# Decoder layer on one core: x loaded two tiles ahead, copies held until weights are in, a fixed first group of experts, a last stage with a buffer for every tile

## The chip, the cores and the metric

The program runs on one core of one Trainium2 chip. The core has TensorE (PE, matmuls), VectorE (DVE), ScalarE (ACT), GpSimd (POOL) and SyncE (SP), which here only issues transfers. SP, ACT and POOL each have a DMA queue; 16 DMA engines serve all of them. The metric is the device time of one execution in microseconds (us).

## The reference, cut to what matters

One step of a hybrid decoder layer in fp32, with 1024 prompt tokens and 8 requests of 8 new tokens (1088 tokens, 9 tiles of 128, the last of 64 rows).

```python
h = RMSNorm(x); p = h @ w_in            # 1024 -> 192 (q) + 128 (kv) + 32 (rope) + 3 * 512
o_A = latent attention (causal for the prompt; a paged cache of 8192 for the requests)
o_B = dilated sliding-window attention, three patterns merged
x += concat(RMSNorm(o_A), RMSNorm(o_B)) @ w_out
x += routed_experts(RMSNorm(x))         # 32 SwiGLU experts, each token goes to 2
y = RMSNorm(x)                          # final norm
# further outputs: new cache rows, and each request's window of 2048 rows shifted by 8
```

## The kernel before

The program is seven stages, one after the other, each a block that ends in a barrier and in clearing its semaphores (`program`, L2429): `project`, `attend_prompt`, `attend_latent`, `attend_window`, `mix_and_route`, `experts`, `combine`. There is no scheduler: each engine's program is written by hand, and semaphores join them.

`project` (L148) walks over the 9 tiles. For a tile, SP loads x and the rotary angles; ACT and DVE make the normalised `a_xn` (statistic L331, product with `g_mix` L334); PE transposes it and multiplies by `w_in` (L411), whose columns come in four blocks; then come the small norms with `g_q` and `g_kv` (the latents), the rotary key (`a_kr_t`, L371) and the matmuls with `w_uq`, `w_uk` and `w_uv`. On PE the transposes of the next tile stand ahead of this tile's `w_uq` matmuls (L425). SP's queue first issues tile 0's x, all gains and weights (L238 to L245), and then, in a loop, x of tile i + 1 when `a_xn` of tile i is done, and the stores of the tile. POOL's queue holds 64 copies of the requests' windows (`shift_window`, L140; 1020 KB each, from memory to memory), eight per tile, each batch let go by the tile's first projection. At the end SP loads the first pairs of heads for the prompt's attention.

`attend_prompt` (L486) starts with DVE writing zeros into the unused 32 partitions of eight buffers (L690, L691), before PE's first scores.

At the end of `attend_window` SP issues the loads of the next stage's weights and then of tile 0's o and x (`load_mix_weights`, L1114). `mix_and_route` (L1366) runs over the 9 tiles: norm of o, transposes (L1501), `w_out` (L1541), second norm, router; SP loads o and x of the next tile and stores `x_mid` and `h_ffn`. After the last tile a plan is made, mainly by DVE: tokens of each expert are counted, the experts are sorted by their counts, and each assignment gets a place. The fullest expert goes to blocks of 128 (the late blocks); the others stand in 8 groups of four (the last of three), each expert having a strip of 32 rows in each of 3 passes (2 in the last two groups: `PASSES`). What exceeds an expert's rows goes to late blocks too. `ex_token` and `ex_goal` (L1830, L1831) are the lists of rows to gather and to scatter to. SP then reads the first group's numbers and loads its `w_gate` (8 loads of 1 MB).

`experts` (L1835): POOL gathers the rows of a pass into three buffers that are `mix_w_out`'s space (L1941) and scatters results (L1948); PE transposes the rows (L1997) and runs gate, up (L2023) and down (L2048). One buffer each for gate/up and down weights: 8 loads of 1 MB per matrix and group, two groups of loads in flight. Then a loop over the late blocks (L2092 to L2114), whose number is known only at run time; its gather (L1974) is issued in that loop.

`combine` (L2230): per tile y = two gathered rows by their gates plus x, then the final norm. There are two buffers of each; SP loads x and the two parts of y for a tile when DVE is done with the tile before the last (`summed`), ACT's queue stores.

## Time and profile before

| what | value |
|---|---|
| time, median of 3 runs (lowest, highest) | 1918.81 us (1916.45, 1929.32) |
| the profiled execution, its span | 1922.03 us, 1920.2 us |
| mean granted clock of PE | 0.917 |
| PE busy; DVE; ACT; POOL | 81%; 29%; 22%; 12% |
| moved by DMA | 513.61 MB |

A row of a timeline reads: start in us, duration in us, engine, line, operation, output<-inputs, shape, how many in a row (x8), and in brackets how long the engine had been idle and what ended it (`<-`). PE is a matmul, PEld a weight load. In the table of windows "PEclk" is the granted clock of TensorE as a share of full speed.

### The profile page before, as it was taken

Reading aid. Unit: us, or ns where it says so; the run is one execution under the profiler, and the core shown is the slowest. Engines: PE = TensorE matmul, PEld = TensorE weight load, DVE = VectorE, ACT = ScalarE, POOL = GpSimd, SP = SyncE. Lnnn points to the kernel's source line nnn. Section 1 sums busy time; section 2 is a strip of 40 time slices with the busy share of each in tenths; the row PEclk is TensorE's granted clock in tenths of the full one; section 3 lists DMA queues with packets and bytes.
Section 4 is the critical chain, followed back from the end, with each engine's and each line's share of the span. In section 5 each row is a group of like instructions: output and inputs, shape, how many; then the busy total and the mean of one; then the engine's idle time right before and its main releaser. Section 6 shows DMA issues by size and latency. Waiting matters only on the chain. (4 is left out here: it accounts for less than half of the span.)

```text
span 1920.2 us, 28826 instructions
## 1 busy us (share of the span) xinstructions
PE 1563.5 (81%) x11257; PEld 770.7 (40%) x11257; DVE 563.4 (29%) x1698; ACT 419.5 (22%) x893; POOL 227.8 (12%) x280
## 2 busy tenths in 40 slices
PE   6699999699988788787455899659999999989730
PEld 3345444355544365555233455433333333322210
DVE  0222222266666412323222355520011001000016
ACT  1112112155555412222011243200010010000012
POOL 0000100000000076763000000010010011010000
PEclk9799999899999969999677899769999999999875
DMA  9599999712322099996699223198999999999638
GB/s 337 194 303 293 304 312 293 171 28 66 110 88 72 23 340 334 356 339 225 244 413 388 94 97 121 55 406 348 408 401 419 412 405 407 413 406 424 250 128 271
DMA packets 136677, 513.61 MB, mean 267 GB/s; under 512 B 24808, under 2 KB 65448, under 8 KB 106152
## 3 DMA queue, kind: packets, MB, share of 16 engines
q1 hardware_dynamic: 110664, 340.88, 47.2%
q0 software_dynamic: 23520, 166.48, 24.4%
q10 hardware_dynamic: 2384, 4.72, 0.7%
q8 instruction: 78, 1.28, 0.3%
q14 instruction: 31, 0.25, 0.0%
HBM read 462.91 MB, written 116.23 MB: 302 GB/s over the span
## 5 line engine op out<-in xcount | busy, mean ns | idle before, releaser
L411 PE MATMUL a_bank<-a_w_in,a_x_t 128*128 128x512 f32 (+1 forms) x576 | 232.2, 564 | 8.0 <-DVE a_x_t L343 5.9
L852 POOL DMA_INDIRECT lat_turned_pages<-cache_blocks,lat_block_index x128 | 121.3, 947 | 404.5 <-DVE lat_row_index L1014 365.8
L2023 PE MATMUL ex_up_bank<-ex_matrix,ex_x_t 128*32 128x512 f32 x1376 | 158.7, 605 | 9.6 <-DMA ex_matrix<-w_up 9.6
L411 PEld LDWEIGHTS a_bank<-a_w_in,a_x_t 128*128 128x128 f32 x576 | 109.6, 192 | 125.4 <-issue 100.0
L2023 PE MATMUL ex_gate_bank<-ex_matrix,ex_x_t 128*32 128x512 f32 x1376 | 153.5, 595 | 0.0
L1541 PE MATMUL mix_bank<-mix_w_out,mix_o_t 128*128 128x512 f32 x288 | 128.3, 604 | 1.8 <-DVE mix_o_t L1718 1.0
L655 ACT ACTIVATE b_scores<-b_scores,b_low 128x256 f32<-128x256 f32 (+7 forms) x128 | 99.1, 775 | 121.1 <-DVE b_low L706 120.5
L913 PE MATMUL lat_sum_bank<-lat_rows,lat_probs_t 128*64 128x128 f32 x1024 | 69.5, 285 | 37.2 <-DVE lat_probs_t L1041 34.3
L607 PE MATMUL b_turn<-ident,b_scores 128*128 128x128 f32 x576 | 86.5, 280 | 15.6 <-ACT b_probs_t L664 10.9
L2048 PE MATMUL ex_gate_bank<-ex_matrix,ex_hidden_t 128*32 128x512 f32 x688 | 92.1, 595 | 2.2 <-DVE ex_hidden_t L2187 0.8
L2023 PEld LDWEIGHTS ex_up_bank<-ex_matrix,ex_x_t 128*32 128x32 f32 x1376 | 44.8, 112 | 117.4 <-issue 102.9
L2048 PE MATMUL ex_up_bank<-ex_matrix,ex_hidden_t 128*32 128x512 f32 x688 | 91.6, 592 | 0.0
L607 PEld LDWEIGHTS b_turn<-ident,b_scores 128*128 128x128 f32 x576 | 63.7, 141 | 58.7 <-issue 43.7
L2023 PEld LDWEIGHTS ex_gate_bank<-ex_matrix,ex_x_t 128*32 128x32 f32 x1376 | 44.5, 110 | 104.2 <-issue 102.5
L587 PE MATMUL b_scorebank<-b_k_t,b_q_t 128*128 128x512 f32 (+3 forms) x192 | 71.2, 507 | 14.9 <-DVE b_k_t L691 14.7
L1541 PEld LDWEIGHTS mix_bank<-mix_w_out,mix_o_t 128*128 128x128 f32 x288 | 55.0, 193 | 68.5 <-issue 66.1
L892 PE MATMUL lat_score_bank<-lat_turned_pages,lat_q_blocks 32*64 32x512 f32 x1280 | 77.5, 621 | 5.2 <-ACT lat_probs L978 4.9
L1948 POOL DMA_INDIRECT expert_rows<-mix_w_out,ex_goal x22 | 21.2, 964 | 473.7 <-DVE mix_w_out L2193 409.2
L622 PE MATMUL b_sum<-b_probs_t,b_v 128*64 128x512 f32 (+3 forms) x384 | 75.4, 501 | 1.0
L913 PEld LDWEIGHTS lat_sum_bank<-lat_rows,lat_probs_t 128*64 128x64 f32 x1024 | 57.7, 141 | 45.7 <-issue 38.8
L2178 DVE TENSOR_TENSOR mix_w_out<-mix_w_out,ex_up_bank 128x512 f32<-128x512 f32 x8 | 5.5, 686 | 220.0 <-PE ex_up_bank L2023 220.0
L1224 PE MATMUL win_score_bank<-win_k_t,win_q_now 128*16 128x512 f32 (+1 forms) x192 | 33.1, 853 | 44.7 <-DMA win_k_t<-k_sw_t 44.7
(367 smaller groups left out, 1848.6 us busy)
## 6 DMA issues: line engine op xcount, KB each, us to landing
ex_matrix<-w_gate SPq DMA_DIRECT2D x62, 1024.0 KB, 13.5
ex_matrix<-w_up SPq DMA_DIRECT2D x62, 1024.0 KB, 15.9
ex_matrix<-w_down SPq DMA_DIRECT2D x62, 1024.0 KB, 15.1
sw_v_new<-state_sw_v POOLq DMA_DIRECT2D x32, 1020.0 KB, 15.2
sw_k_new<-state_sw_k POOLq DMA_DIRECT2D x32, 1020.0 KB, 17.9
win_k_t<-window_k_t SPq DMA_DIRECT2D x8, 2560.0 KB, 16.1
win_v<-window_v SPq DMA_DIRECT2D x8, 2560.0 KB
com_y<-expert_rows SPq DMA_DIRECT2D x16, 512.0 KB, 7.3
```

The lines of the kernel that those rows point to most:

```text
L411: last = mm(proj[n][:, 0:width], x_t[:, k, :], w_in[:, k, c0:c0 + width], start=(k == 0), stop=(k == KC - 1))
L587: last = mm(score_bank[h][:, c:c + w], q_t[u][h][:, at], k_t[u][h][:, c:c + w], start=True, stop=True)
L607: last = transpose(turn[h][:, (k - 4 * j) * P:(k - 4 * j + 1) * P], scores[h][s % 2][:, k * P:(k + 1) * P], ident[:, :])
L622: last = mm(sum_bank[h * 64:(h + 1) * 64, q0:512], v[u][:, k, h * 64:(h + 1) * 64], probs_t[h][g % 2][:, k, q0:512], start=(k == 0), stop= ...
L655: nc.scalar.activation(scores[h][s % 2][:, 0:width], scores[h][s % 2][:, 0:width], ACT.Exp, bias=low[h][:, s % 16:s % 16 + 1], accum_out=t ...
L852: gp.indirect_dma_start(out=turned_pages[s][b][:, d, :, :].rearrange("p a n -> p (a n)"), out_offset=None, in_=t["cache_blocks"], in_offse ...
L892: last = mm(score_bank[half(b), j * 512:(j + 1) * 512], q_blocks[strip, 2 * i + b, cb, :], turned_pages[s][b][strip, :, cb, :], start=(cb ...
L913: last = mm(sum_bank[half(b), 0:KV_LORA], probs_t[:, a, half(b)], rows[s][b][:, a * KV_LORA:(a + 1) * KV_LORA], start=(a == 0), stop=(a == ...
L1224: last = mm(score_bank[strip(c), c0:c0 + width], q_now[u][:, c, :], k_t[u][:, c, c0:c0 + width], start=True, stop=True)
L1541: last = mm(mixed_bank[:, cols], o_t[:, k, :], w_out[:, k, cols], start=(k == 0), stop=(k == KC - 1))
L2023: last = mm(banks[p][strip(j), :], x_t[p][:, k, strip(j)], chunk(m, j, k, 0), start=(k == 0), stop=(k == KC - 1))
L2048: last = mm(bank[strip(j), :], hidden_t[p][:, k, strip(j)], chunk(m, j, k, cols), start=(k == 0), stop=(k == FC - 1))
```

## The change

- In `project`, x of tile 1 is loaded after the second block of `w_in` columns, and each later x two tiles ahead. `g_mix` has a semaphore of its own; the latents' gains are waited for where they are used. POOL first writes the zeros that DVE wrote at the start of `attend_prompt`, then waits until the last weights are in, and then starts its copies as before.
- `load_mix_weights` issues o and x of tile 0 first.
- The first group of experts is always experts 0 to 3, with 96 rows each. Their 8 loads of `w_gate` are issued by SP at the very start of `mix_and_route`. The plan sorts the other 28, and has a few more operations. POOL gathers the first group's rows within `mix_and_route`, once the tokens are known.
- In `experts`, the late loop's first gather is issued ahead of group 7's scatters, and each loop step gathers for the next (one more gather than is used).
- In `combine`, every tile has buffers of its own for x and y; the space of the mix and expert stages is freed before. SP loads y, both parts in one transfer, and stores the results; ACT's queue loads x and the final gain. The gates are read in place.

```diff
@@ -57,10 +57,11 @@
+FIXED = STRIPS
-SLOT_BLOCKS = STRIP_BLOCKS + LATE_BLOCKS
+SLOT_BLOCKS = STRIP_BLOCKS + LATE_BLOCKS + 1
@@ -233,8 +234,11 @@
             load_angles(0)
-            sp.dma_start(g_mix[:, :], row_broadcast(t["norm_mix"])).then_inc(gain_in, 16)
+            sp.dma_start(g_mix[:, :], row_broadcast(t["norm_mix"])).then_inc(mix_gain_in, 16)
             for n, (c0, width) in enumerate(COLUMNS):
+                if n == 2:
+                    wait(xn_done, 1)
+                    load_x(P)
                 sp.dma_start(w_in[:, :, c0:c0 + width], t["w_in"].rearrange("(k p) n -> p k n", p=P)[:, :, c0:c0 + width]).then_inc(columns_in[n], 16)
@@ -244,13 +248,16 @@
-            @stepped(sp, TILES - 1)
+            @stepped(sp, TILES - 2)
-                wait(xn_done, i + 1)
-                load_x(i * P + P)
+                wait(xn_done, i + 2)
+                load_x(i * P + 2 * P)
+            store(TILES - 1, (TILES - 2) * P)
+            wait(q_rotated, TILES - 1)
+            load_angles((TILES - 1) * P)
@@ -263,6 +270,8 @@
         def _(gp):
+            t["pairs"].clear(nc.gpsimd)
+            gp.wait_ge(weights_in, 16 * N_W)
             for n in range(2 * DEC_BATCH * SHIFT_PARTS):
@@ -329,7 +338,7 @@
-                dve.wait_ge(gain_in, 16 * 3)
+                dve.wait_ge(mix_gain_in, 16)
@@ -349,6 +358,7 @@
+                dve.wait_ge(gain_in, 16 * 2)
@@ -454,7 +464,14 @@
-        self.shared_in = sem("shared_in")
+        self.shared_in, self.padded = sem("shared_in"), sem("padded")
+
+    def clear(self, eng):
+
+        for u in range(2):
+            for h in range(2):
+                eng.memset(self.q_t[u][h][QK:P, :], 0.0).then_inc(self.padded, 1)
+                eng.memset(self.k_t[u][h][QK:P, :], 0.0).then_inc(self.padded, 1)
@@ -685,11 +702,6 @@
-                for u in range(2):
-                    for h in range(2):
-                        v_.memset(q_t[u][h][QK:P, :], 0.0).then_inc(padded, 1)
-                        v_.memset(k_t[u][h][QK:P, :], 0.0).then_inc(padded, 1)
-
@@ -1106,21 +1118,21 @@
+    sp.dma_start(m.o[:, :], t["o_cat"][0:P, :]).then_inc(m.o_in, 16)
+    sp.dma_start(m.x[:, :], t["x_all"][0:P, :]).then_inc(m.x_in, 16)
-    sp.dma_start(m.o[:, :], t["o_cat"][0:P, :]).then_inc(m.o_in, 16)
-    sp.dma_start(m.x[:, :], t["x_all"][0:P, :]).then_inc(m.x_in, 16)
@@ -1347,11 +1359,20 @@
+        self.gathered = [nc.alloc_semaphore(f"ex_gathered{p}") for p in range(3)]
+    def gather(self, gp, t, n, p):
+
+        gp.indirect_dma_start(out=t["mix"].w_out[:, p, :], out_offset=None, in_=t["h_ffn"],
+                              in_offset=bass.IndirectOffsetOnAxis(ap=self.token[:, n:n + 1], axis=0)).then_inc(self.gathered[p], 16)
+
-        return [sp.value_load(self.order[0:1, 1 + STRIPS * g + j:2 + STRIPS * g + j], min_val=0, max_val=EXPERTS - 1) for j in range(EXPERTS_IN[g])]
+        if g == 0:
+            return range(FIXED)
+        first = 1 + STRIPS * (g - 1)
+        return [sp.value_load(self.order[0:1, first + j:first + j + 1], min_val=0, max_val=EXPERTS - 1) for j in range(EXPERTS_IN[g])]
@@ -1458,6 +1481,9 @@
+
+                for half in range(2):
+                    t["expert"].load_half(sp, t, 0, half, t["expert"].experts_of(sp, 0))
@@ -1485,10 +1511,6 @@
-                sp.wait_ge(order_kept, 1)
-                first_group = t["expert"].experts_of(sp, 0)
-                for half in range(2):
-                    t["expert"].load_half(sp, t, 0, half, first_group)
@@ -1765,23 +1787,28 @@
+                v_.tensor_scalar(key_row[:, 0:FIXED], iota[:, 0:FIXED], -1.0, -1e5, ALU.mult, ALU.add)
+                plan(v_.tensor_scalar(key_col[:, :], key_col[:, :], sorted_col, fixed_key, ALU.mult, ALU.add))
...
+                v_.tensor_scalar(table[:, 0:1], base[:, :], sorted_col, None, ALU.mult)
+                v_.tensor_scalar(table[:, 1:2], within[:, :], sorted_col, fixed_row, ALU.mult, ALU.add)
+                plan(v_.tensor_scalar(table[:, 2:3], room[:, :], sorted_col, fixed_room, ALU.mult, ALU.add))
@@ -1827,8 +1854,15 @@
-                v_.tensor_copy(t["expert"].token[:, :], router_bank[:, 0:SLOT_BLOCKS])
+                v_.tensor_copy(t["expert"].token[:, :], router_bank[:, 0:SLOT_BLOCKS]).then_inc(tokens_known, 1)
+
+            @block.gpsimd
+            def _(gp):
+                gp.wait_ge(h_stored, 16 * TILES)
+                gp.wait_ge(tokens_known, 1)
+                for p in range(PASSES[0]):
+                    t["expert"].gather(gp, t, p, p)
@@ -1935,11 +1969,9 @@
-                    if g > 0:
-                        for u in range(2):
-                            gp.wait_ge(x_turned[u], nth(g - 1, p) + 1)
-                    gp.indirect_dma_start(out=x[p][:, :], out_offset=None, in_=t["h_ffn"],
-                                          in_offset=bass.IndirectOffsetOnAxis(ap=w.token[:, nth(g, p):nth(g, p) + 1], axis=0)).then_inc(gathered[p], 16)
+                    for u in range(2):
+                        gp.wait_ge(x_turned[u], nth(g - 1, p) + 1)
+                    w.gather(gp, t, nth(g, p), p)
@@ -1952,11 +1984,11 @@
-                for p in range(PASSES[0]):
-                    gather(0, p)
+                    if g == GROUPS_OF_STRIPS - 1:
+                        gather(g + 1, 0)
@@ -1965,10 +1997,9 @@
-                        gp.wait_ge(x_turned[u], b + STRIPPED)
-                    gp.wait_ge(gathered[0], 16 * b + 16 * USES[0])
+                        gp.wait_ge(x_turned[u], b + (STRIPPED + 1))
-                    nc.gpsimd.tensor_copy(token_now[:, :], w.token[:, bass.ds(b + STRIPPED, 1)]).then_inc(token_copied, 1)
+                    nc.gpsimd.tensor_copy(token_now[:, :], w.token[:, bass.ds(b + (STRIPPED + 1), 1)]).then_inc(token_copied, 1)
@@ -2236,111 +2268,76 @@
...
-        x = [sb(f"x{u}", [P, D_MODEL]) for u in range(2)]
-        y = [sb(f"y{u}", [P, 2, D_MODEL]) for u in range(2)]
...
+        x, y = [sb(f"x{i}", [P, D_MODEL]) for i in range(TILES)], [sb(f"y{i}", [P, TOP_K, D_MODEL]) for i in range(TILES)]
...
+                rows = t["expert_rows"][0:TOP_K * ROWS, :].rearrange("(c a p) d -> a p c d", c=TOP_K, p=P)
+                for i in range(TILES):
...
+                    sp.dma_start(y[i][0:n, :, :], rows[i][0:n, :, :]).then_inc(y_in[i], 16)
...
+                for i in range(TILES):
...
-                    wait_apart(sp, t, summed[u], r)
-                    sp.dma_start(x[u][0:n, :], t["x_mid"][bass.ds(i * P, n), :]).then_inc(y_in[u], 16)
-                    for c in range(TOP_K):
-                        sp.dma_start(y[u][0:n, c, :], t["expert_rows"][bass.ds(i * P + c * ROWS, n), :]).then_inc(y_in[u], 16)
...
+                    sp.wait_ge(normed[i], 1)
+                    sp.dma_start(t["y_all"][i * P:i * P + n, :], y[i][0:n, 0, :]).then_inc(stored, 16)
...
-                    after(dve, stored[u], 16 * r)
...
+                for i in range(1, TILES):
...
+                act.dma_start(x[0][:, :], t["x_mid"][0:P, :]).then_inc(x_in[0], 16)
+                act.dma_start(g_final[:, :], row_broadcast(t["norm_final"])).then_inc(gain_in, 16)
+                for i in range(1, TILES):
...
+                    act.dma_start(x[i][0:n, :], t["x_mid"][i * P:i * P + n, :]).then_inc(x_in[i], 16)
...
-                    act.dma_start(t["y_all"][bass.ds(i * P, n), :], out[u][0:n, :]).then_inc(stored[u], 16)
...
+                for i in range(TILES):
...
@@ -2457,6 +2457,8 @@
+            if phase is experts:
+                late_ctx.close()
```

SP's program at the start of `project`, before. `a_w_in` comes in four column blocks, of 352 and three times 512 columns:

```order
L205 DMA a_x<-x_all 128x1024
L208 DMA a_angles<-c_angles 128x32
L236 DMA a_g_mix<-norm_mix 128x1024
L238 DMA a_w_in<-w_in 128x8x352
L240 DMA a_g_q<-norm_q_latent 128x192
L241 DMA a_g_kv<-norm_kv_latent 128x128
L238 DMA a_w_in<-w_in 128x8x512 x3
L242 DMA a_w_uq<-w_uq 128x768
L243 DMA a_w_uq<-w_uq 64x768
L244 DMA a_w_uk<-w_uk 128x512
L245 DMA a_w_uv<-w_uv 128x512
L205 DMA a_x<-x_all 128x1024
```

The same place of SP's program in the changed kernel:

```order
L206 DMA a_x<-x_all 128x1024
L209 DMA a_angles<-c_angles 128x32
L237 DMA a_g_mix<-norm_mix 128x1024
L242 DMA a_w_in<-w_in 128x8x352
L244 DMA a_g_q<-norm_q_latent 128x192
L245 DMA a_g_kv<-norm_kv_latent 128x128
L242 DMA a_w_in<-w_in 128x8x512
L206 DMA a_x<-x_all 128x1024
L242 DMA a_w_in<-w_in 128x8x512 x2
L246 DMA a_w_uq<-w_uq 128x768
L247 DMA a_w_uq<-w_uq 64x768
L248 DMA a_w_uk<-w_uk 128x512
```

The second x has moved from behind all weights to behind the second column block.

SP's program from the last weight loads of `attend_window` into `mix_and_route`, before (`mix_o` and `mix_x` are a tile's o and x):

```order
L1121 DMA mix_plan<-c_plan 128x5
L1121 DMA mix_earlier<-c_earlier 32x128
L1122 DMA mix_o<-o_cat 128x1024
L1123 DMA mix_x<-x_all 128x1024
L1184 UNCONDITIONAL_BRANCH
L1457 UNCONDITIONAL_BRANCH
L1474 DMA mix_o<-o_cat 128x1024
L1466 DMA mix_x<-x_all 128x1024
```

And in the changed kernel:

```order
L1135 DMA mix_plan<-c_plan 128x9
L1135 DMA mix_earlier<-c_earlier 32x128
L1196 UNCONDITIONAL_BRANCH
L1480 UNCONDITIONAL_BRANCH
L1385 DMA ex_matrix<-w_gate 128x2048 x8
L1500 DMA mix_o<-o_cat 128x1024
L1492 DMA mix_x<-x_all 128x1024
```

Eight loads of `w_gate` now stand in the queue ahead of the loads of tile 1.

SP's program in `combine`, before, up to the first steps of the loop:

```order
L2271 DMA com_g_final<-norm_final 128x1024
L2274 DMA sw_k_new<-swk_all 8x4096
L2274 DMA sw_v_new<-swv_all 8x4096
L2279 DMA com_x<-x_mid 128x1024
L2281 DMA com_y<-expert_rows 128x1024 x2
L2279 DMA com_x<-x_mid 128x1024
L2281 DMA com_y<-expert_rows 128x1024 x2
```

And the whole of it in the changed kernel:

```order
L2287 DMA com_y<-expert_rows 128x2x1024 x8
L2287 DMA com_y<-expert_rows 64x2x1024
L2290 DMA sw_k_new<-swk_all 8x4096
L2290 DMA sw_v_new<-swv_all 8x4096
L2294 DMA y_all<-com_y 128x1024 x8
L2294 DMA y_all<-com_y 64x1024
```

The loads of x have left this queue, all loads of y stand at its head, and the stores have come to it.

## Rows read from the trace of the kernel before

**Rows 1.** Windows: from:to, us, busy us (instructions) of each engine, PEclk, DMA share, GB/s.

```profile
core 0: us, PE busy (x) PEld busy (x) DVE busy (x) ACT busy (x) POOL busy (x), PEclk, DMA share, GB/s
0.00:8.00 8.00, 0.00 (x0) 0.00 (x0) 0.15 (x1) 2.73 (x4) 0.20 (x4) 1.00 0.50 131
92.00:128.30 36.30, 34.22 (x111) 17.56 (x110) 8.77 (x29) 6.59 (x17) 3.83 (x8) 1.00 0.94 303
1053.00:1266.30 213.30, 179.12 (x675) 104.81 (x675) 104.66 (x435) 64.13 (x144) 0.00 (x0) 0.89 0.34 120
1266.30:1852.30 586.00, 532.46 (x4452) 179.92 (x4452) 56.54 (x84) 47.25 (x78) 45.29 (x52) 0.96 0.92 374
1324.00:1392.00 68.00, 67.12 (x612) 22.61 (x608) 7.36 (x11) 5.97 (x10) 5.81 (x6) 1.00 0.99 403
1852.30:1920.20 67.90, 0.00 (x0) 0.00 (x0) 36.88 (x46) 14.28 (x28) 0.00 (x0) 0.50 0.80 274
```

**Rows 2.** Timeline of POOL: the first copy of each of the first three batches.

```profile
26.35 0.70 POOL L140 DMA_DIRECT2D sw_v_new<-state_sw_v  x1 [25.91 <-PE a_bank L411]
...
85.25 0.49 POOL L140 DMA_DIRECT2D sw_v_new<-state_sw_v  x1 [54.80 <-PE a_bank L411]
...
121.55 0.49 POOL L140 DMA_DIRECT2D sw_v_new<-state_sw_v  x1 [32.47 <-PE a_bank L411]
```

**Rows 3.** Timeline of the projections' first tile: three waits.

```profile
15.28 1.28 DVE L334 SCALAR_TENSOR_TENSOR a_xn<-a_x,a_stat,a_g_mix 128x1024 f32<-128x1024 f32 x1 [5.81 <-DMA a_g_kv<-norm_kv_latent]
...
61.03 1.06 ACT L275 ACTIVATE a_squares<-a_x 128x1024 f32<-128x1024 f32 x1 [33.66 <-DMA a_x<-x_all]
...
65.62 1.65 PE L425 MATMUL a_bank<-a_w_uq,a_cq_t 128*128 128x384 f32 x2 [16.92 <-DVE a_kr_t L371]
```

**Rows 4.** DMA issues from 80 to 116 us: KB each, us to landing.

```profile
kn_t<-a_kn_t SPq DMA_DIRECT2D x1, 256.0 KB, 4.3
...
kv_all<-a_ckv SPq DMA_DIRECT2D x1, 64.0 KB, 19.5
```

**Rows 5.** Timeline at the start of the prompt's attention.

```profile
374.90 0.91 DVE L690 MEMSET b_q_t<- 32x1024 f32 x1 [5.84 <-PEq L2462]
...
383.48 1.19 PE L587 MATMUL b_scorebank<-b_k_t,b_q_t 128*128 128x128 f32 x4 [14.70 <-DVE b_k_t L691]
```

**Rows 6.** Timeline of the mix stage's first tiles.

```profile
1062.39 16.42 PE L1541 MATMUL mix_bank<-mix_w_out,mix_o_t 128*128 128x512 f32 x32 [0.78 <-ACT mix_o_t L1614]
1062.84 0.63 ACT L1596 ACTIVATE mix_squares<-mix_o 128x512 f32<-128x512 f32 x1 [0.60 <-DMA mix_o<-o_cat]
...
1064.92 1.41 DVE L1658 SCALAR_TENSOR_TENSOR mix_o_n<-mix_o,mix_o_stat,mix_g_out 128x512 f32<-128x512 f32 x2
```

**Rows 7.** Timeline from the end of the plan into the experts' first group.

```profile
1264.08 0.21 DVE L1830 CAST ex_token<-mix_router_bank 128x54 int32<-128x54 f32 x1 [6.11 <-PE mix_router_bank L1582]
...
1266.34 0.94 POOL L1941 DMA_INDIRECT mix_w_out<-h_ffn,ex_token  x1 [377.46 <-POOLq L2462]
...
1274.76 1.97 PE L1997 MATMUL ex_turn_bank<-ident,mix_w_out 128*128 128x128 f32 x8 [10.71 <-DMA mix_w_out<-h_ffn,ex_token]
...
1284.10 2.30 PE L2023 MATMUL ex_gate_bank<-ex_matrix,ex_x_t 128*32 128x512 f32 x12
```

**Rows 8.** Timeline of the late block.

```profile
1813.68 1.94 PE L2092 MATMUL ex_turn_bank<-ident,mix_w_out 128*128 128x128 f32 x8 [11.24 <-DMA mix_w_out<-h_ffn,ex_token_now]
...
1816.45 9.71 PE L2100 MATMUL ex_gate_bank<-ex_matrix,ex_x_t 128*128 128x512 f32 x16 [0.82 <-issue]
...
1826.00 7.03 PE L2104 MATMUL ex_up_bank<-ex_matrix,ex_x_t 128*128 128x512 f32 x16
...
1842.61 0.69 DVE L2227 COPY mix_w_out<-ex_up_bank 128x512 f32<-128x512 f32 x1 [7.32 <-PE ex_up_bank L2114]
```

**Rows 9.** Last stage: DVE's first work (timeline), GB/s in 40 slices, DMA in all.

```profile
1862.98 0.17 DVE L2296 COPY com_gates_now<-gates 128x2 f32<-128x2 f32 x1 [10.54 <-DMA com_y<-expert_rows]
...
GB/s 34 337 152 306 354 407 419 287 36 342 330 347 258 320 424 378 306 316 412 328 316 414 357 255 325 412 308 253 364 386 195 253 234 12 0 308 0 260 159 43
DMA packets 5104, 18.61 MB, mean 274 GB/s; under 512 B 608, under 2 KB 608, under 8 KB 5088
```

130 lines of the change are left out of this document (53 added, 77 removed).

## The prediction

> **What bounds the kernel now.** I read the windows first, by stage and for two stretches in which nothing stops [rows 1]. TensorE (PE) is busy 179 of 213 us in the mix stage, 532 of 586 in the experts, and not at all in the last 67.9 us; a steady tile of the projections has it busy 34.22 of 36.30. So PE is the bound except where it is stopped, and a change elsewhere pays only where it ends one of its stops. The timeline then shows each stop that the change touches [rows 2 to 8], and the last stage is a matter of DMA and VectorE (DVE). Durations are from the profiled execution, which took 1922.0 us, 3.2 above the median 1918.8; the sum is made on the former and taken off the latter.
>
> **Projections, x earlier and copies held.** GpSimd's (POOL) first copy of each tile marks the tile's start, since it waits for that tile's first projection: 26.35, 85.25, 121.55 [rows 2]. (The first came after 25.91 us of idling, the third 32.47 after the second batch.) The first period is 58.90 us, the second 36.30; the excess is 22.6. Its cause is x of tile 1: ScalarE (ACT) waits 33.66 us on it until 61.03, and PE, in whose program that tile's transposes stand ahead of tile 0's w_uq matmuls, sits idle 16.92 us before 65.62 [rows 3]. The load stood behind all weights in SP's queue, and eight copies of 1020 KB shared the engines with it. In the new order it stands after the second column block, so it lands soon after 20 and the excess goes: **-22.6**. Each later load goes one tile earlier too, and steady tiles are bound by PE, so nothing more comes from those.
>
> **Projections, g_mix alone.** The first normalisation started at 15.28 after 5.81 us idle for the KV gain, so its statistic was there by 9.5 [rows 3]. x, the angles and g_mix are 1.05 MB together, and the first 8 us move 131 x 8 = 1.05 MB [rows 1]: g_mix is there by about 9. The first column block, 1.44 MB, is 3.6 us more at the 403 GB/s of a full stretch, so it is in by about 13.5 and is the last thing waited for. I take **-5.5**; bounds 0 and -5.8.
>
> **The held copies.** Weights and x come to some 10.6 MB, in by about 33 at that rate, so the copies of tile 0 start about 33 and not 26.35 - 5.5 = 20.9, while tile 1 now starts at 85.25 - 28.1 = 57. A tile moves 303 x 36.3 = 11.0 MB, a DMA share of 0.94, so 34.2 us of a 36.3 us period. The late start leaves a backlog of up to 10.6 us (34.2 less the 23.6 between 33 and 57), shrinking by 2.1 per tile. What hides it: x is asked for two tiles ahead, some 31 us before it is needed. **0**; if that cover fails, up to +10.6. A warning stands in the landings: a 64 KB store took 19.5 us beside the copies where a 256 KB one took 4.3 in a quiet moment [rows 4]. The Trainium skill (DMA: Bandwidth & Descriptors, Queues, rings and completion order) has each DMA engine round-robin between queue rows by packets, so a small transfer shares with large ones and is not put behind all of them; by that rule the x loads get their turn and the term stays 0.
>
> **Zeros by POOL.** DVE writes eight 32x1024 zero fills from 374.90, and PE, idle 14.70 us, starts at 383.48 when the last is done; what released it is that fill and no load [rows 5]. POOL has nothing to do until 26 us, so eight fills there are hidden, even at several times DVE's 0.91 us (no row has a POOL fill of this size; at ten times, 73 us, the copies would start that late and the backlog rival would decide). 383.48 - 374.90 = **-8.6**; bounds -7 and -9.
>
> **Mix stage start.** SP now issues eight 1 MB gate loads before tile 1's o: 8.39 MB at 403 GB/s are 20.8 us from about 1054.4, so o lands near 1078.5; ACT and DVE took 1062.84 to 1066.33, 3.5 us, to normalise it [rows 6]. PE could transpose tile 1 at 1082, and is free at 1062.39 + 16.42 = 1078.8. Loss **+4.0** (3.2 plus part of a colder start; bounds 0, if o shares fairly, and +10, if x and the stores of two tiles are late as well). o and x of tile 0 ahead of the stage's weights: 0 (at most -1, hidden under this same wait). The three POOL gathers in this stage wait for tokens and block nobody: POOL's queue is empty there. The plan's six more small DVE operations, at 0.1 to 0.2 us each (the cast of the tokens took 0.21 [rows 7]), add 0.9.
>
> **Experts' start.** Before, tokens were known at 1264.3, the gathers were issued at 1266.34 after the barrier, the first landed 8.4 us later at 1274.76, and PE's gate matmuls began at 1284.10, after three tiles of transposes with about 1.75 us of gather wait between them [rows 7]. Now the gathers go at 1264.3 + 0.9 = 1265.2, against 1266.34, and the loads of w_gate, 8.39 MB that shared the engines with them, are gone: first landing about 7 us after issue, at 1272.2, then three transposes of 1.97 without gaps and a copy of about 1.3: gates start about 1279.5, **-4.6**, bounds -2 and -8. It carries through, since PE is busy 67.12 of 68 us in a later group [rows 1] with DMA at 0.99. That row is also a limit: w_up is still issued only at the stage's start, and if weights rather than PE set these groups, part of it is given back (the -2).
>
> **The late block.** PE waits 11.24 us, 1802.4 to 1813.68, for a gather issued at the end of the strips. Issued before group 7's scatters, it has landed long before. The gate pass then took 9.71 us where the up pass, equally 16 matmuls, took 7.03 [rows 8]: the first half of it ran at the lower clock after the wait, so 2.7 more goes. About 0.2 from the transposes: **-14.1**; bounds -11 and -15.
>
> **Last stage.** 67.9 us, of which DVE is busy 36.88 and DMA 0.80 at 274 GB/s [rows 1], 18.61 MB in all; DVE first works after 10.54 us of waiting, and only two tiles are ever in flight: the slices of GB/s fall to 152 and 36 between batches [rows 9]. Now every load is issued at once, y on SP's queue and x on ACT's. With the two sharing 403 GB/s, y gets half, so its first five tiles (5.24 MB) take 26 us and with 1.6 of start are in at 27.6; DVE then needs 36.88/9 = 4.1 us for each of five more: 48 to 50, plus 4 to 5 for the last store: about 55, **-13**. Bounds: 18.61 MB at 403 GB/s with 3 of start and end are 49 (-19), and at 274 there is no gain. The Trainium skill (DMA: Bandwidth & Descriptors, Rules for kernel authors) says spreading DMAs over SP, ACT and GpSimd doesn't raise bandwidth, as they run on the same 16 engines. If 274 is already what these 4 KB rows give, by that rule the term is 0 and the kernel 1868; if 274 is only the pauses between two-tile batches, it is -13.
>
> **Sum.** -22.6 - 5.5 + 0 - 8.6 + 4.0 - 4.6 - 14.1 - 13 = -64.4. 1918.8 - 64.4 = 1854.4, taken as **1855**.
>
> **Rivals.**
> (a) The last stage is bound by bandwidth: for it, DMA share 0.80 already; against it, 403 in the experts' stretch, and the pauses between batches. Time 1855 + 13 = 1868.
> (b) The projections become DMA-bound: held copies and earlier x give back the backlog. For it, share 0.94 and the store of 19.5 us; against it, the two-tile lead. 1855 + 10.6 = 1866.
> (c) The gate loads hold up two tiles of the mix stage: +10 in place of +4, 1861.
> (d) Everything overlaps better (fair sharing at the mix start, last stage at 49): 1855 - 4 - 6 = 1845.
> (e) Slower than before: fixing experts 0 to 3 in the first group gives each 96 rows, and those above go to late blocks. One late block runs from 1813.68 to 1843.3 [rows 8], some 30 us without its wait. Three more would give 1855 + 89 = 1944. It decides once three of the four experts have over 96 tokens; the mean load is 2176/32 = 68, and by the reference's router on its inputs these four have 71, 71, 75 and 68.
>
> **How the numbers follow.** Forecast as it stands (1846 to 1863) 0.58, (a) 0.15, (b) 0.11, (c) 0.07, (d) 0.07, (e) 0.01, and 0.01 for no net change. The range 1841 to 1870 takes in the forecast and (a) to (d), each with some miss at its edge, so about 0.85. About 1% is what a measurement can tell from no change: faster by more than that 0.97, within 0.02, slower 0.01.
>
> **What would show it.** POOL's first copies at about 33, 57 and 93; PE's first projection at about 14; no wait of PE for a_kr_t. Attention's first matmul within 1 us of its stage's start. PE's second mix tile 3 to 4 us late, with ACT waiting on mix_o. Gate matmuls of group 0 about 13 us after the experts' start, not 18. No gather wait before the late block and equal gate and up passes. Last stage 55 us with DVE nearly solid after tile 4. The prediction is wrong if POOL's fills push the copies past 50, if ACT waits for x in tiles 2 to 8, or if late blocks number more than one.

## The result, and the profile after

The changed kernel takes 1890.34 us (median of 4 runs, 1888.32 to 1890.91) against 1920.68 us for the kernel before in the same comparison: a ratio of 0.9837, with an interval of 0.9815 to 0.9858. That is 30 us faster where 64 were forecast, and outside the range of 1841 to 1870. The profiled execution has a span of 1888.7 us against 1920.2, so the two traces differ by 31.5 us, and what follows accounts for these.

Nine marks, the same instruction in both traces (before: [rows 1], [rows 2], [rows 5] to [rows 8] and their neighbours), show where the time went:

| mark | before | after | lead | gained in between | forecast |
|---|---|---|---|---|---|
| POOL's copies of tile 2 | 121.55 | 119.42 | 2.1 | -2.1 | -28.1 |
| first scores of the prompt's attention | 383.48 | 372.69 | 10.8 | -8.7 | -8.6 |
| first transposes of the mix stage | 1059.67 | 1048.75 | 10.9 | -0.1 | 0 |
| out projection of mix tile 2 | 1098.45 | 1095.45 | 3.0 | +7.9 | +4.0 |
| token list | 1264.08 | 1262.56 | 1.5 | +1.5 | +0.9 |
| first gate matmul of the experts | 1284.10 | 1278.65 | 5.5 | -3.9 | -5.5 |
| last result copy of the strips | 1802.51 | 1799.27 | 3.2 | +2.2 | 0 to +2.6 |
| last result copy of the late block | 1842.61 | 1825.17 | 17.4 | -14.2 | -14.1 |
| end | 1920.2 | 1888.7 | 31.5 | -14.1 | -13 |

The forecast's -4.6 for the experts' start holds the +0.9 of the token list, so the two rows together are -2.4 against -4.6. Three terms are within 1.5 us of their forecast: the zeros, the late block and the last stage. The projections are 26 us short of theirs, and they are the miss; the mix stage and the experts add about 8 more, and the other terms give some 1.4 back.

Stretches in which nothing differs also vary from run to run. From the first scores to the mix stage's first transposes the traces below take 676.0 to 684.4 us (676.2 before, 676.1 after), so a few us in a trace are read only inside the stage where the edit lies.

The projections. The timeline of POOL in the changed kernel, the first copy of each of the first four batches (compare [rows 2]):

```profile
37.66 0.70 POOL L141 DMA_DIRECT2D sw_v_new<-state_sw_v  x1 [27.32 <-DMA a_w_uv<-w_uv]
...
57.79 0.49 POOL L141 DMA_DIRECT2D sw_v_new<-state_sw_v  x1 [16.04 <-PE a_bank L421]
...
119.42 0.49 POOL L141 DMA_DIRECT2D sw_v_new<-state_sw_v  x1 [57.81 <-PE a_bank L421]
...
155.73 0.49 POOL L141 DMA_DIRECT2D sw_v_new<-state_sw_v  x1 [32.48 <-PE a_bank L421]
```

Tile 1 starts at 57.79, where 57 was forecast. The long period is still there, only one tile later: 61.63 us from tile 1 to tile 2, and 36.31 after that. The timeline of all engines in that period shows what stops it:

```profile
50.84 21.48 SPq L230 DMA_DIRECT2D k_sw_t<-a_k_sw_t  x1
...
72.43 17.82 SPq L233 DMA_DIRECT2D q_t<-a_q_t  x1
90.29 2.83 SPq L209 DMA_DIRECT2D a_angles<-c_angles  x1
96.38 0.17 DVE L328 TENSOR_TENSOR a_rot_k<-a_bank,a_angles 128x16 f32<-128x16 f32 x1 [36.45 <-DMA a_angles<-c_angles]
...
97.24 0.44 PE L425 MATMUL a_bank<-ident,a_cq 128*128 128x128 f32 x1 [19.14 <-DVE a_kr L333]
```

These are SP's issues (SPq), the second number being how long an issue took. Two stores of tile 0 take 21.48 and 17.82 us merely to be issued. The angles of tile 1, 16 KB, stand behind them and are issued at 90.29. DVE waits 36.45 us for them, and PE 19.14. In the kernel before, the same stores were issued at 78 to 79 us, after the copies had drained, and took 0.4 us each.

What the queues did meanwhile, from the DMA view of the changed kernel from 62 to 72 us (packets, MB, share of the 16 engines):

```profile
DMA packets 185, 3.05 MB, mean 305 GB/s; under 512 B 68, under 2 KB 138, under 8 KB 138
...
q0 software_dynamic: 92, 3.00, 93.0%
q1 hardware_dynamic: 92, 0.04, 1.3%
```

POOL's queue q0 and SP's queue q1 move the same number of packets, 92 each. But the copies' queue moved 3.00 MB / 92 = 33 KB per packet on average, and the stores' queue 0.04 MB / 92 = 0.4 KB. (The 33 KB are an average: 138 of the 185 packets are under 8 KB, so the copies' bytes are in about 46 packets of some 65 KB, and the other half of their packets is small.) So the queues share turns, not bytes. The 256 KB stores issued at 48 to 51 us landed 44 us later, two of the four:

```profile
kn_t<-a_kn_t SPq DMA_DIRECT2D x1, 256.0 KB, 44.4
k_sw_t<-a_k_sw_t SPq DMA_DIRECT2D x1, 256.0 KB, 44.2
```

The mix stage (compare [rows 6]). o of tile 1 comes late, as forecast, but the tile after the wait is slow too. In the kernel before, tile 1's matmuls and then the mark of tile 2:

```profile
1080.73 14.00 PE L1541 MATMUL mix_bank<-mix_w_out,mix_o_t 128*128 128x512 f32 x32 [1.04 <-DVE mix_o_t L1718]
...
1098.45 11.83 PE L1541 MATMUL mix_bank<-mix_w_out,mix_o_t 128*128 128x512 f32 x27
```

And in the changed kernel:

```profile
1051.46 16.46 PE L1563 MATMUL mix_bank<-mix_w_out,mix_o_t 128*128 128x512 f32 x32 [0.78 <-ACT mix_o_t L1636]
1072.48 1.97 PE L1523 MATMUL mix_turn<-ident,mix_o_n 128*128 128x128 f32 x8 [4.55 <-DVE mix_o_n L1680]
1075.18 16.55 PE L1563 MATMUL mix_bank<-mix_w_out,mix_o_t 128*128 128x512 f32 x32 [0.73 <-issue]
...
1095.45 13.98 PE L1563 MATMUL mix_bank<-mix_w_out,mix_o_t 128*128 128x512 f32 x32
```

PE waits 4.55 us. Then the transposes take 1.97 us where 1.04 is usual, and the 32 matmuls of tile 1 take 16.55 us, where they took 14.00 before. The windows show the granted clock (PEclk): 0.59 of full speed from 1072.5 to 1082, that is mostly at the lower of its two levels (1.2 of 2.4 GHz), and full speed after.

```profile
1072.50:1082.00 9.50, 8.77 (x18) 4.50 (x19) 3.35 (x5) 1.83 (x4) 0.00 (x0) 0.59 0.66 218
1082.00:1091.50 9.50, 9.50 (x23) 4.13 (x22) 1.75 (x4) 1.54 (x5) 0.00 (x0) 1.00 0.01 3
```

The experts' start (compare [rows 7]):

```profile
1262.56 0.21 DVE L1857 CAST ex_token<-mix_router_bank 128x55 int32<-128x55 f32 x1 [6.95 <-PE mix_router_bank L1604]
1263.56 0.94 POOL L1367 DMA_INDIRECT mix_w_out<-h_ffn,ex_token  x1 [385.53 <-DVE ex_token L1857]
...
1273.03 4.35 SPq L1385 DMA_DIRECT2D ex_matrix<-w_up  x8
1273.07 5.65 PE L2029 MATMUL ex_turn_bank<-ident,mix_w_out 128*128 128x128 f32 x24 [10.55 <-PEq L2464]
```

The gathers go 1.0 us after the list, and PE transposes all three tiles without a gap (x24). But the next stage begins only at 1273.0, 10.5 us after the list, against 4.0 before, and `w_up` is issued with it.

The late block has lost its wait (compare [rows 8]); the gate matmuls are at full pace at once:

```profile
1801.59 7.13 PE L2132 MATMUL ex_gate_bank<-ex_matrix,ex_x_t 128*128 128x512 f32 x16 [1.29 <-DVE ex_x_t L2251]
```

The last stage, as a row of windows: 54.0 us against 67.9, DMA at 0.93 and 345 GB/s against 0.80 and 274 [rows 1].

```profile
1834.70:1888.70 54.00, 0.00 (x0) 0.00 (x0) 35.10 (x37) 14.28 (x28) 0.00 (x0) 0.50 0.93 345
```

### The profile page after: what moved, and what is told of

Its sections match the earlier page's. It is cut to its first block and busy times, and to the rows that moved or that the text cites. A ratio compares the mean times of both kernels' runs of the same rounds, so it can differ in the third digit from the quotient of the medians.

```text
span 1888.7 us, 28626 instructions
## 1 busy us (share of the span) xinstructions
PE 1564.9 (83%) x11257; PEld 772.2 (41%) x11257; DVE 555.7 (29%) x1686; ACT 419.4 (22%) x893; POOL 236.0 (12%) x289
## 5 line engine op out<-in xcount | busy, mean ns | idle before, releaser
L2055 PE MATMUL ex_up_bank<-ex_matrix,ex_x_t 128*32 128x512 f32 x1376 | 159.0, 606 | 12.5 <-DMA ex_matrix<-w_up 12.5
L624 PE MATMUL b_turn<-ident,b_scores 128*128 128x128 f32 x576 | 86.5, 280 | 15.5 <-ACT b_probs_t L681 10.9
L925 PEld LDWEIGHTS lat_sum_bank<-lat_rows,lat_probs_t 128*64 128x64 f32 x1024 | 57.7, 141 | 45.7 <-issue 38.8
L1367 POOL DMA_INDIRECT mix_w_out<-h_ffn,ex_token x23 | 22.0, 957 | 405.9 <-DVE ex_token L1857 385.5
## 6 DMA issues: line engine op xcount, KB each, us to landing
ex_matrix<-w_down SPq DMA_DIRECT2D x62, 1024.0 KB, 12.5
```

What stands on the lines that cost most here:

```text
L624: last = transpose(turn[h][:, (k - 4 * j) * P:(k - 4 * j + 1) * P], scores[h][s % 2][:, k * P:(k + 1) * P], ident[:, :])
L925: last = mm(sum_bank[half(b), 0:KV_LORA], probs_t[:, a, half(b)], rows[s][b][:, a * KV_LORA:(a + 1) * KV_LORA], start=(a == 0), stop=(a == ...
L1367: gp.indirect_dma_start(out=t["mix"].w_out[:, p, :], out_offset=None, in_=t["h_ffn"], in_offset=bass.IndirectOffsetOnAxis(ap=self.token[:, ...
L2055: last = mm(banks[p][strip(j), :], x_t[p][:, k, strip(j)], chunk(m, j, k, 0), start=(k == 0), stop=(k == KC - 1))
```

## The experiments

Theory A, formed from these rows: the copies and the projections' stores share DMA by turns. As long as a batch of copies is in flight, stores with small packets crawl, SP's queue fills, and everything behind them waits. (That the queue is full is an inference: the trace shows only how long SP's issues take.) Holding the first batch until 37.7 us puts it in the way of tile 0's stores, and tile 1, starting 27 us sooner, sends its own batch in behind it: 16.7 MB without a pause up to about 90 us. Theory B: the bytes alone set the time, whatever the order. Theory C: only the angles' place behind the stores in SP's queue matters. The kernel before was timed beside every run; ratios are to it. They are formed from the single runs and differ from the quotient of the medians by up to 0.3%. The changed kernel itself was not timed beside them.

| run | median us | ratio, interval | copies of tile 1, tile 2 at | first scores at |
|---|---|---|---|---|
| the changed kernel | 1890.34 | 0.9837, 0.9815 to 0.9858 | 57.79, 119.42 | 372.69 |
| copies not held | 1893.26 | 0.9881, 0.9851 to 0.9911 | 83.26, 119.56 | 372.81 |
| all batches a tile later | 1880.33 | 0.9822, 0.9785 to 0.9859 | (first batch 57.75), 94.03 | 362.94 |
| angles on ScalarE's queue | 1877.63 | 0.9795, 0.9775 to 0.9815 | 58.80, 104.51 | 357.92 |
| x loads back | 1890.68 | 0.9871, 0.9835 to 0.9907 | 57.55, 119.39 | 372.64 |
| x loads back, copies not held | 1889.12 | 0.9853, 0.9822 to 0.9884 | 82.67, 118.97 | 372.21 |
| batches 4, 7 x 8, 4 | 1870.79 | 0.9748, 0.9716 to 0.9780 | 58.15, 94.45 | 350.36 |
| batches 8, 0, 7 x 8 | 1882.52 | 0.9808, 0.9782 to 0.9835 | (none), 93.75 | 365.69 |
| gate loads after the last tile | 1883.29 | 0.9818, 0.9795 to 0.9841 | | |
| gathers back in the experts | 1898.33 | 0.9901, 0.9863 to 0.9939 | | |
| late gather back in its loop | 1901.42 | 0.9920, 0.9894 to 0.9946 | | |
| before with the new last stage only | 1907.95 | 0.9944, 0.9927 to 0.9962 | | |
| both mends | 1861.89 | 0.9705, 0.9677 to 0.9733 | 57.49, 93.79 | 353.85 |

Measured against the changed kernel's interval, four of these ratios stand clear of it: the batches 4, 7 x 8, 4 and both mends below it, the two runs with gathers moved back above it. (The kernel before with the new last stage is compared with the kernel before alone.) The intervals of the others touch it or overlap it, so there the rows decide and not the time.

### Copies not held

```diff
-            gp.wait_ge(weights_in, 16 * N_W)
```

> The changed kernel with the wait for the last weights taken out of GpSimd's queue, so that the first eight copies go at about 21 us instead of 37.7. In the changed kernel tile 2's copies start at 119.4 instead of the 94 that was forecast, since DVE waits 36.4 us for tile 1's angles. Theory A (held batch and tile 1's batch stand back to back, 16.7 MB from 37.7 to about 90, and tile 0's stores of small packets crawl beside them and fill SP's queue): without the hold the first batch is drained by about 53, the stores of tile 0 get through between the batches, the wait for angles falls to under 10 us, tile 2 starts near 100 to 105 with some 5 us of new stops of PE for late weights, and the time is about 1872 to 1880. Theory B (the whole is limited by the bytes, 19 MB before tile 1's batch in either order): no change, 1890 within 4. Theory C (the angles stand behind the stores in SP's queue, whatever the copies do): no change either, 1890.

No gain, where theory A had 10 to 18 us. It had put the new stops for weights at some 5 us, and they are 20: without the hold it is the weights that come late. The timeline of PE shows two stops for column blocks of `w_in` where none was in the changed kernel:

```profile
38.19 9.28 PE L420 MATMUL a_bank<-a_w_in,a_x_t 128*128 128x512 f32 x16 [10.17 <-DMA a_w_in<-w_in]
57.32 9.95 PE L420 MATMUL a_bank<-a_w_in,a_x_t 128*128 128x512 f32 x16 [9.85 <-DMA a_w_in<-w_in]
```

Tile 1's batch goes at 83.26, tile 2's at 119.56. Holding the copies does what it says for tile 0, and tile 1 pays it back. And x earlier, without the hold, brings tile 1 only from 85.25 to 83.26. By this run's time alone theories B and C, which both had no change, stand as well as A or better. It also gives the term of g_mix: with the first copies let go by the first projection again, they go at 21.47 against 26.35, which is 4.9 us sooner.

### All batches a tile later

```diff
-            gp.wait_ge(weights_in, 16 * N_W)
...
-                    gp.wait_ge(projected, 4 * (n // SHIFTS_A_TILE) + 1)
+                    gp.wait_ge(projected, 4 * (n // SHIFTS_A_TILE + 1) + 1)
```

> The changed kernel with every batch of eight copies let go one tile later (tile 1 to tile 8 instead of 0 to 7), the wait for weights dropped as it has no effect there. Theory A: the first batch goes at about 57.8, alone; tile 0's stores find a quiet queue at 48 to 52 and land within 5 us, tile 1's angles are there in time, tile 2 starts at about 94, and 25 us are gained in the projections; the last batch, let go at about 312, runs beside the last tile's stores and the loads of the first pairs of heads and gives back 0 to 10. Time 1865 to 1875. Theory B (bytes): half of it at most, since the stretch before tile 1 is emptied of 8.4 MB but the end of the stage gets them, 1880 to 1890. Theory C (queue order): the wait for angles stays near 36 us, 1890.

The projections did what the prediction had forecast for the change: batches at 57.75, 94.03 and 130.32, PE never stopped. The 25.4 us are partly given back at the stage's end, by the same mechanism: there the last batch meets SP's loads for the first heads. The timeline of SP, then PE's first scores:

```profile
316.77 25.07 SPq L489 DMA_DIRECT2D b_k_t<-kn_t  x1
...
355.52 0.83 SPq L233 DMA_DIRECT2D q_t<-a_q_t  x1
```

```profile
362.94 1.20 PE L603 MATMUL b_scorebank<-b_k_t,b_q_t 128*128 128x128 f32 x4 [21.71 <-PEq L2463]
```

One load takes 25.07 us to issue, the last tile's stores stand behind it, and PE waits 21.71 us at the barrier in place of 6.05. So the return was 15.7 us, above the 0 to 10 expected. The time of 1880.3 is outside A's 1865 to 1875 and at the edge of B's 1880 to 1890; the marks in the projections are A's.

### Angles on ScalarE's queue

```diff
-                wait(q_rotated, i + 1)
-                load_angles(i * P + P)
...
+                if not is_last:
+                    act.wait_ge(q_rotated, i + 1)
+                    act.dma_start(angles[:, :], t["c_angles"][bass.ds(i * P + P, P), :]).then_inc(angles_in, 16)
```

> The changed kernel with the angles loaded by ScalarE's queue at the end of its tile step, instead of by SP behind ten stores. Copies held and let go as in the changed kernel. Theory C (queue order alone): angles of tile 1 land at about 52 to 55, no wait, tile 2 at about 94, time 1865. Theory A: the angles come in time, but tile 0's stores still land 24 to 44 us late, at 92 to 95, and tile 1 needs their buffers (kn_t, v, k_sw_t, q_t) from about 84 on, so a new stop of 8 to 15 us takes the place of the one of 19 on PE; tile 2 at 105 to 112, time 1875 to 1885. Theory B: 1885 to 1890.

Tile 2 at 104.51 is half a us ahead of theory A's 105 to 112, 1877.6 us is within its time, and both are far from C's 94 and 1865. Theory B falls by the rows: the same bytes and the same copies, and tile 2 starts 15 us sooner. The angles are in before PE needs them, and the next thing that is late takes their place, the store of tile 0's `kn_t` (43.2 us to landing here), whose buffer DVE wants again; PE stops for 7.30 us:

```profile
92.78 0.69 DVE L383 COPY a_kn_t<-a_bank 128x512 f32<-128x512 f32 x1 [12.33 <-DMA kn_t<-a_kn_t]
```

So C holds for 15 of the 25 us only: the order in SP's queue decides which buffer is late, the copies in flight decide that something is.

### x loads back, and both moves undone

```diff
-                if n == 2:
-                    wait(xn_done, 1)
-                    load_x(P)
...
-                wait(xn_done, i + 2)
-                load_x(i * P + 2 * P)
+                wait(xn_done, i + 1)
+                load_x(i * P + P)
```

> The changed kernel with the loads of x put back where they were (tile 1's x behind all weights, each later one a tile ahead), copies held. Theory A: with the copies out of the way the x of tile 1 lands by about 38, well before it is needed at 50, so tile 1 still starts at about 57.8 and nothing changes: 1890 within 3. Rival D (the earlier x loads are what brings the gain of the first tile, or what overloads the engines at 58 to 90): the time moves by more than 5 us, to 1880 if they overload, to 1900 or more if they carried the gain.

Nothing changed, as theory A has it: tile 1 starts at 57.55 us with x back in its old place. Once the copies are held, x of tile 1 comes in time from behind the weights too. So it is the hold that brought tile 1 from 85 to 58, and not the earlier load of x. And with the hold taken out as well:

> The changed kernel with both moves in the projections undone: x loads where they were, and copies not held (zeros by GpSimd and g_mix's own semaphore stay). Theory A (the two moves together only moved a stop of the first tile into the second, since tile 2's batch started at 119.42 in the changed kernel and at 121.55 before): tile 1 starts near 80 and tile 2 near 116 to 120, and the time is that of the changed kernel, 1887 to 1892. Rival (the moves are worth most of the gain measured): 1905 or more.

1889.1 us and tile 2 at 118.97: neither move in the projections, nor both together, brings anything in this kernel. PE's stop in the first tile then is one for a column block of `w_in`, no longer one for x:

```profile
57.80 8.89 PE L414 MATMUL a_bank<-a_w_in,a_x_t 128*128 128x512 f32 x16 [21.71 <-DMA a_w_in<-w_in]
```

Tile 2 comes 2.6 us sooner than in the kernel before. That can be what the separate semaphore of g_mix left, but part of it may be scatter: in the run below whose projections are those of the kernel before, tile 2's copies go at 120.20 and not at 121.55.

### Other sizes of the batches

```diff
-                if n % SHIFTS_A_TILE == 0:
-                    gp.wait_ge(projected, 4 * (n // SHIFTS_A_TILE) + 1)
+                if n in (0, 60) or n % SHIFTS_A_TILE == 4:
+                    gp.wait_ge(projected, 4 * ((n + 4) // SHIFTS_A_TILE) + 1)
```

> The changed kernel, copies held until the weights are in, with four of them let go in tile 0, eight in each of tiles 1 to 7 and four in tile 8, instead of eight in tiles 0 to 7. Theory A (what costs is that copies are still in flight when tile 0's transposed stores are issued at 48 to 52, and that the next batch then joins them): four copies are drained by about 49, the stores land within some 6 us, tile 1's angles are in time and tile 2's batch starts at 94; the last four are drained by about 325, before the barrier, so nothing is paid there (the run with all batches a tile later paid 15.7 us at that barrier). 25 us less than the changed kernel: 1864 to 1868. Rival (any copies beside tile 0's weights and stores stall tile 1): tile 2's batch at 105 or later, 1875 or more.

Tile 2's batch at 94.45, PE without a stop, 19.6 us less than the changed kernel. The four 256 KB stores of tile 0 now land in 4.5 to 7.3 us, where they took 44. The first two:

```profile
kn_t<-a_kn_t SPq DMA_DIRECT2D x1, 256.0 KB, 5.9
v_mla<-a_v SPq DMA_DIRECT2D x1, 256.0 KB, 7.3
```

That is the mechanism shown by a size alone: the same held start, the same bytes in all, four copies fewer in front of tile 0's stores. Those four copies are 4.2 MB, some 11 us at the 392 GB/s that the copies reach alone (39 to 47 us in the changed kernel), so by bytes alone they are not worth the 25 us. At the stage's end PE waits 8.72 us where 6.05 is usual, so 22.3 of the 25 us reach the attention, slightly less than was expected. About 2.4 more are lost by the mix stage's start, in a stretch that the edit does not touch (678.5 us here); that is within its scatter of 676.0 to 684.4.

The second size leaves the held batch whole and takes away what joined it:

```diff
-                    gp.wait_ge(projected, 4 * (n // SHIFTS_A_TILE) + 1)
+                    tile = n // SHIFTS_A_TILE
+                    gp.wait_ge(projected, 4 * (tile + (tile > 0)) + 1)
```

> The changed kernel with the held batch of eight in tile 0, none in tile 1, eight in each of tiles 2 to 8: the held batch is still in flight at 48 to 52, when tile 0's transposed stores are issued, but no second batch joins it. Theory A (the stop needs the second batch, which keeps the engines full up to about 90): stores and angles land by about 65, before PE runs out of tile 1's projections at 78, tile 2 starts at 94, and some 15 us are paid at the barrier at the stage's end, as where every batch came a tile later; time about 1880. Rival (the held batch alone is enough, since it fills the engines at the moment of the stores): DVE waits for angles beyond 78 and tile 2 starts at 100 or later.

DVE waits 11.62 us for the angles and has them at 71.22, before PE runs out of work at 78, and tile 2 starts at 93.75:

```profile
71.22 0.17 DVE L329 TENSOR_TENSOR a_rot_k<-a_bank,a_angles 128x16 f32<-128x16 f32 x1 [11.62 <-DMA a_angles<-c_angles]
```

The stores still take long (19.6 us for `kn_t`), but not too long. PE pays at the stage's end, 24.74 us of waiting, 18.7 more than usual where 15 were expected. So it takes both batches, one behind the other, to stop PE.

### Gate loads after the mix stage's last tile

```diff
-                for half in range(2):
-                    t["expert"].load_half(sp, t, 0, half, t["expert"].experts_of(sp, 0))
...
                 finish(LAST)
+                for half in range(2):
+                    t["expert"].load_half(sp, t, 0, half, t["expert"].experts_of(sp, 0))
```

> The changed kernel with the eight loads of the first group's w_gate issued by SP after the last tile's loads and stores of the mix stage, instead of at its very start. In the changed kernel the mix stage lost 7.9 us on the kernel before up to tile 2's out projection: 4.55 us of PE waiting for tile 1's o, and the rest from a second tile run at the lower clock after it. Theory A (those loads ahead of tile 1's o are the whole of it): both go, the mix stage is 7 to 9 us shorter, the gates still land before the experts start, 1881 to 1884. Rival (the slow second tile has another cause): only the wait goes, 1885 to 1887. Rival (late gate loads collide with the last tiles or with the gathers of tokens): 1888 to 1892.

From the first transposes to tile 2's out projection it takes 38.2 us, against 46.7 in the changed kernel and 38.8 before. Tile 1's matmuls are back at 14.00 us:

```profile
1078.36 14.00 PE L1562 MATMUL mix_bank<-mix_w_out,mix_o_t 128*128 128x512 f32 x32 [1.04 <-DVE mix_o_t L1739]
```

So both the wait and the slow tile behind it were the price of those eight loads at that place. The medians differ by 7 us, but the ratios by 0.2% with overlapping intervals, so this too rests on the rows. (The profiled execution was this run's longest, 1892.69 us; its excess lies ahead of the mix stage, which starts at 1057.86 where it starts at 1048.75 in the changed kernel's trace.)

### Gathers back in the experts' stage

```diff
-            @block.gpsimd
-            def _(gp):
-                gp.wait_ge(h_stored, 16 * TILES)
-                gp.wait_ge(tokens_known, 1)
-                for p in range(PASSES[0]):
-                    t["expert"].gather(gp, t, p, p)
...
+                for p in range(PASSES[0]):
+                    w.gather(gp, t, p, p)
```

> The changed kernel with GpSimd's three gathers of the first group moved back from the mix stage into the start of the experts' stage; the gate loads stay early. In the changed kernel the barrier after the mix stage came 10.5 us after the token list (SP's w_up loads at 1273.03), in the kernel before 4.0 us after it (1268.04). Theory A (the barrier waits for the gathers to land, and w_up is held back by it): w_up is issued about 6.5 us earlier, near 1266.5, the first gate matmul comes 2 to 4 us later, near 1281 to 1282.5, and PE's waits for w_up, 12.5 us in all, shrink by 6 to 9; the time 1884 to 1889. Rival P (PE alone sets the experts' stretch): the later start is passed on, 1892 to 1895. Rival (the barrier is late for another reason): w_up stays at 1273.

The barrier did wait for the gathers: `w_up` is issued 2.0 us after the token list here, 10.5 us in the changed kernel. But it gained nothing: 1898.3 us lies above all that was expected, also above the rival's 1892 to 1895, and I had the better side wrong. The gathers now share the engines with `w_up`, their tiles come one by one, and the first gate matmul comes 6.8 us later (at 1285.47, 5.6 us later counted from the token list):

```profile
1275.70 1.97 PE L2024 MATMUL ex_turn_bank<-ident,mix_w_out 128*128 128x128 f32 x8 [11.96 <-DMA mix_w_out<-h_ffn,ex_token]
...
1279.47 1.97 PE L2024 MATMUL ex_turn_bank<-ident,mix_w_out 128*128 128x128 f32 x8 [1.80 <-DMA mix_w_out<-h_ffn,ex_token]
...
1283.57 1.97 PE L2024 MATMUL ex_turn_bank<-ident,mix_w_out 128*128 128x128 f32 x8 [2.13 <-DMA mix_w_out<-h_ffn,ex_token]
```

From the token list to the strips' last copy it takes 544.3 us against 536.7. PE's waits for `w_up` fell by 2.2 us only, from 12.5 to 10.3, and its waits for `w_gate` and `w_down` rose by 2.6. So 5.6 of the 7.6 us are PE's later start, and issuing `w_up` 7 us earlier bought nothing; the other 2 us are not explained. From the token list to the strips' last copy, the traces with early gathers take 533.3 to 536.7 us, so these are worth 8 to 11 us against this run.

### The late gather, and the last stage alone

```diff
-                    if g == GROUPS_OF_STRIPS - 1:
-                        gather(g + 1, 0)
...
-                        gp.wait_ge(x_turned[u], b + (STRIPPED + 1))
+                        gp.wait_ge(x_turned[u], b + STRIPPED)
+                    gp.wait_ge(gathered[0], 16 * b + 16 * USES[0])
```

> The changed kernel with the late block's gather back in the late loop, issued only when the strips are done. Theory A: PE waits about 11.2 us for it, and the gate pass after it runs its first half at the lower clock, 9.7 us in place of 7.1; the time is 13 to 15 us longer, about 1904.5. Rival (the wait alone, with the slower gate pass due to something else): 11 us longer, 1901.5.

The wait and the slow gate pass come back together:

```profile
1808.33 1.94 PE L2122 MATMUL ex_turn_bank<-ident,mix_w_out 128*128 128x128 f32 x8 [11.36 <-DMA mix_w_out<-h_ffn,ex_token_now]
1811.10 9.30 PE L2130 MATMUL ex_gate_bank<-ex_matrix,ex_x_t 128*128 128x512 f32 x16 [0.82 <-issue]
```

The granted clock over the gate pass was 0.76 here and 1.00 in the changed kernel. 9.30 against 7.13 is 2.2 us for the clock, and 11.36 for the wait: 13.5 in the rows. The medians differ by 11.1 us, the ratios by 0.83%, or 16 us, so the comparison of times doesn't tell 11 from 14, and the rows do.

For the last stage the kernel before was given the new `combine` (the function as in the change, with the release of the earlier stages' space ahead of it) and nothing else.

> The kernel before with nothing changed but the last stage (buffers for every tile, y loads on SP, x loads on ScalarE's queue). In the changed kernel that stage takes 53.9 us against 67.9. Theory A (the term stands by itself): 14 us less than the kernel before, about 1904.5. Rival (the short last stage depends on what ends before it, such as the copies long done or the late block's clock): 8 us less or fewer.

The stage takes 53.8 us, from 1852.7 to 1906.5, as in the changed kernel, and the span is 13.7 us shorter. The median is 10.7 us less, with an interval of 7 to 14 us, which takes in both theory A's 14 and the rival's 8. By the rows the term stands by itself and at its full size. The run changes the number of buffers, the queues and the merging of the two parts of y together, so it does not say which of them brought how much.

### Both mends

The changed kernel with the batches of four, seven times eight and four, and with the gate loads after the last tile.

> The changed kernel with both mends: copies as four, seven times eight, four over tiles 0 to 8, and the first group's w_gate loads issued after the mix stage's last tile. If the two lie in different stages and add (the run with the copies alone gave 1870.8 against 1890.3, that with the gate loads alone 1883.3): 1890.3 - 19.5 - 7.0 = 1864, between 1860 and 1867. If they share something (the clock after a stop, or a stage's barrier), 1868 or more.

1861.9 us, a ratio of 0.9705 (0.9677 to 0.9733): the two add, and this version beats both kernels, the changed one by 28 us. PE still waits 12.8 us at the end of the projections, where 6.05 would do.

## Why the prediction was wrong, point by point

- **x earlier, -22.6, and g_mix, -5.5: given back, and the first for the wrong reason.** Tile 1 did start at 57.8, but it was the hold that brought it there: with x in its old place it starts at 57.55, with x early and no hold at 83.26. The wait for x had beside it late column blocks of `w_in`, delayed by the same copies, which the prediction did not see. g_mix was worth 4.9 us at the first copies in the run without the hold, 3.7 in the one with both moves undone. Neither reached the end of tile 1.
- **The held copies, "0": the step that failed.** I had seen the number that mattered, a 64 KB store taking 19.5 us beside the copies [rows 4]. I had counted the backlog in us of engine time (at most 10.6, a slip for 10.2, since 33 to 57 are 24 us and not 23.6; the weights were in at 37.7 and not at 33) and hidden it behind the two-tile lead of x. But x was not what would be late next: tile 0's transposed stores were, and the 16 KB of angles behind them. I never followed SP's queue past x. The price was 25.3 us (119.4 in place of 94.1). Rival (b) named the place and the cause, the copies' backlog, but at less than half its price.
- **The rule of the Trainium skill, read the wrong way round.** From 62 to 72 us the two queues moved 92 packets each. The Trainium skill (DMA: Bandwidth & Descriptors, Queues, rings and completion order) has every DMA engine go round the queues by packets, and the trace agrees. I concluded that small transfers "get their turn"; they do, but a turn was 33 KB on average for the copies and 0.4 KB for the stores, so the rule spoke against this change.
- **Zeros by POOL, -8.6: right**, -8.7. A fill takes 0.95 us there, and all are done by 10.4 us.
- **Mix stage, +4.0: right in mechanism, low in size.** PE waited 4.55 us (forecast 3.2) and the slower tile behind it cost another 3 (I had put "part of a colder start" at 0.8). Measured 7.9, inside the bound of 10 but for another reason than the one given for it: no second tile was late. Rival (c) thus has nearly the price, 10, but not the mechanism.
- **Experts' start, -4.6: half its size, for partly other reasons.** It measured -2.4 with the plan's +1.5, just inside the bounds of -2 and -8. The gathers were early and the transposes without gaps. What I had not seen is that the stage's barrier waits for the gathers, 10.5 us after the list and not 4. The return of 2.2 us by the end of the strips appears in the waits for `w_up`, 12.5 us against 9.6; that this comes from the later issue of `w_up` was not shown, as the run with the earlier issue took off only 2.2 and lost more elsewhere. It may be scatter: in a trace with the same early gathers (the late gather back in its loop) these waits are 9.3 us, and the stretch from the first gate matmul to the strips' last copy takes 517.3 us, where it took 520.6 in the changed kernel and 518.4 before.
- **The plan: +1.5 for +0.9**; the last matmuls of the plan took 7.00 us against 6.17 before. The same matmuls took 5.93 in the run with the gathers back in the experts, so part of the 1.5 is scatter.
- **Late block, -14.1: right**, -14.2.
- **Last stage, -13: right**, -14.1. Rival (a) fell: with all loads in flight the same rows go at 345 GB/s, with many slices above 400, on the same engines. Bandwidth was not the limit at 274; with the pauses gone the same bytes fit into 54 us.
- **Late blocks.** One, as before. The slower rival was not met.

## What to carry to other kernels

When transfers are moved or held, follow every queue past the transfer one has in mind: what stands behind it, with how large packets, and beside which stream it will now run. Large background copies can be spread so that each batch is drained before the next run of small stores is issued; here four copies fewer in front of one tile's stores were worth 20 us, with the same bytes. And a wait of a few us on the matmul engine costs more than itself, since the work behind it starts at the lower clock: 4.55 us became 7.9.
